# A relative-position bias built by broadcast matmuls and masked shifts instead of a trip through DRAM

**Profile.** How to read it: one execution, slowest core, us unless ns; L and a number is a source line. 1 busy time by engine, 2 the same in 40 slices (tenths; PEclk the granted TensorE clock), 3 DMA queues, 4 the chain that set the end, 5 groups by cost and what they waited for, 6 DMA issues and landing times.

```text
span 230.2 us, 2594 instructions; the slowest of 8 cores (226.8 to 230.2 us)
## 1 busy us (share of the span) xinstructions
PE 216.3 (94%) x1073; PEld 117.1 (51%) x1073; DVE 67.8 (29%) x131; ACT 55.6 (24%) x111; POOL 5.4 (2%) x12
## 2 busy tenths in 40 slices
PE   7999999999999999999999997999998999997671
PEld 7799988999933356453843332333223333332120
DVE  0379589910621127716441002020101001010001
ACT  2577498700500124322232121020001100101001
POOL 1000100010020000000000000000000000000000
PEclk9999888877888888888888888888888899999997
DMA  5999999999999999999999999999999999999851
GB/s 144 297 315 332 334 338 367 301 337 344 334 332 327 336 336 364 336 322 330 342 347 320 337 327 343 350 346 344 337 350 337 347 332 317 346 303 333 295 211 46
DMA packets 10053, 73.32 MB, mean 318 GB/s; under 512 B 1280, under 2 KB 2217, under 8 KB 3642
## 3 DMA queue, kind: packets, MB, share of 16 engines
q1 hardware_dynamic: 9792, 72.98, 94.6%
q10 hardware_dynamic: 250, 0.18, 0.3%
HBM read 72.88 MB, written 0.27 MB: 318 GB/s over the span
## 4 chain that ended last, share of the span: by engine, by line
PE 70%; DMA 26%; DVE 1%; issue 1%; ACT 0%; POOL 0%; POOLq 0%; DVEq 0%; SPq 0%
PE ps L439 28%; DMA ring<-w_down 18%; PE ps L459 7%; PE ps L461 7%; PE ps L460 7%; DMA ring<-w_up 4%; DMA ring<-w_last 3%; PE ps L496 3%; PE ps L503 2%; PE ps L765 2%; PE ps L751 1%; PE ps L710 1%; PE ps L641 1%; PE ps L579 1%; PE ps L453 1%
## 5 line engine op out<-in xcount | busy, mean ns | idle before, releaser
L439 PE MATMUL ps<-ring,own 128*64 128x512 f32 x128 | 35.6, 705 | 0.0
L439 PE MATMUL ps<-ring,h2T 128*64 128x512 f32 x128 | 31.7, 649 | 0.3 <-issue 0.3
L439 PE MATMUL ps<-ring,uT 128*64 128x512 f32 x96 | 23.1, 630 | 1.9 <-DMA ring<-w_down 1.2
L439 PEld LDWEIGHTS ps<-ring,h2T 128*64 128x64 f32 x128 | 9.6, 146 | 19.0 <-issue 19.0
L439 PEld LDWEIGHTS ps<-ring,own 128*64 128x64 f32 x128 | 9.5, 155 | 18.9 <-issue 18.8
L1292 DVE TENSOR_SCALAR u<-ps,rs 128x512 f32<-128x512 f32 x4 | 3.0, 751 | 43.8 <-PE ps L439 43.8
L439 PEld LDWEIGHTS ps<-ring,uT 128*64 128x64 f32 x96 | 7.0, 143 | 16.3 <-issue 13.7
L1014 ACT ACTIVATE uT<-ps 128x512 f32<-128x512 f32 x4 | 2.4, 597 | 52.9 <-PE ps L824 52.9
L1040 DVE TENSOR_TENSOR w_lo<-ring,w_hi 128x1024 fp32r<-128x1024 f32 (+1 forms) x12 | 13.4, 1154 | 4.0 <-ACT w_hi L872 3.9
L439 PE MATMUL ps<-ring,oT 128*64 128x512 f32 x48 | 13.3, 705 | 0.5 <-issue 0.5
L872 ACT ACTIVATE w_hi<-ring 128x1024 fp32r<-128x1024 f32 (+1 forms) x12 | 11.5, 997 | 8.5 <-PE ps L461 5.3
(11 more groups left out here) (223 smaller groups left out, 282.2 us busy)
## 6 DMA issues: line engine op xcount, KB each, us to landing
ring<-w_up SPq DMA_DIRECT2D x16, 1024.0 KB, 13.5
ring<-w_down SPq DMA_DIRECT2D x14, 1024.0 KB, 10.2
ring<-w_gate SPq DMA_DIRECT2D x6, 2048.0 KB, 21.5
ring<-w_o SPq DMA_DIRECT2D x3, 2048.0 KB, 26.9
ring<-w_q SPq DMA_DIRECT2D x2, 2048.0 KB, 16.3
ring<-w_out SPq DMA_DIRECT2D x2, 2048.0 KB, 22.2
ring<-w_mv SPq DMA_DIRECT2D x2, 1024.0 KB, 16.6
xT<-xT SPq DMA_DIRECT2D x2, 1024.0 KB, 20.8
```

The source lines that it names most:

```text
L439: ins = pe.matmul(acc[TOK * half:TOK * half + TOK, :], act_of(k), w[:, k, HALF * half:HALF * half + HALF], start=first and k == 0, stop=la ...
```

**Starting point.**

- median of 3 executions: 230.04 us (229.39 to 230.46)
- profiled execution, device time: 232.04 us
- its span, slowest core: 230.2 us (cores 226.8 to 230.2)
- TensorE busy: 216.3 us, 94%
- VectorE, ScalarE busy: 67.8 us, 55.6 us
- GpSimd busy: 5.4 us, 12 instructions
- DMA moved: 73.32 MB, 318 GB/s over the span
- mean granted clock of TensorE, median of each die: 0.990, 0.864

**Computes.**

```python
def swa_attention(q, k, v, rel_bias, sinks):      # 8 heads, 2 kv groups, window 128
    ...
    qi = jnp.arange(BLOCK)[:, None]
    kj = jnp.arange(2 * BLOCK)[None, :]
    dist = qi + BLOCK - kj
    bias = rel_bias.astype(jnp.float32)[t5_bucket(dist)]     # depends on q - k alone
    bias = jnp.transpose(bias, (2, 0, 1)).reshape(G, R, BLOCK, 2 * BLOCK)
    band = (dist >= 0) & (dist < WINDOW)
    ...
    s = jnp.where(valid[None, :, None, None], s + bias, -jnp.inf)
    ...
```

**Patch.** The bias matmul runs 16 times, for 4 heads of a group and 4 blocks of 32 partitions: its weights are one head's column of the table, broadcast to 32 columns, so all 32 partitions of a block hold the same row, 223 values wide; blocks 1 and 3 start 32 values later. ScalarE copies the two banks into `bias`, now after its split of weights 2. GpSimd then shifts the rows in five steps, by 16, 8, 4, 2 and 1 values: one operation multiplies the shifted tile by a mask of the partitions that move, one multiplies the tile in place by the mask of those that stay, one adds the two. The tile is 4 x 223 values a partition, and each step makes it narrower. GpSimd also adds the key mask, which VectorE did. The DRAM scratch tensor, its write and the two gathers are gone, and so are the twenty matmuls on ones behind the bias matmul. The masks are ten more columns of `tab`.

```diff
@@ -91,8 +91,9 @@
           + [(3 * D + HALF * n, 3 * D + HALF * n + HALF, [(3, cols)]) for n, cols in enumerate(LAST_COLS)]]
 
 
-C_ID, C_TRI, C_KCOS, C_KSIN, C_QCOS, C_QSIN, C_PARTS, C_HALVES, C_END = np.cumsum(
-    [0, P, TOK, KT * 16, KT * 16, 16, 16, 3, 2]).tolist()
+C_ID, C_TRI, C_KCOS, C_KSIN, C_QCOS, C_QSIN, C_PARTS, C_HALVES, C_MOVE, C_STAY, C_END = np.cumsum(
+    [0, P, TOK, KT * 16, KT * 16, 16, 16, 3, 2, 5, 5]).tolist()
+SHIFTS, WIDE = 5, 3 * TOK + 31
 
 GM = 32
 G_ATTN, G_MEM, G_Q, G_KV, G_MLP, G_END = np.cumsum([0, KD, KD, 2, 1, KD]).tolist()
@@ -167,8 +167,10 @@
         rep_m, _ = sb("rep_m", M)
         own = sb("own", KD * TOK)[0].rearrange("p (k n) -> p k n", k=KD)
         x_own, _ = sb("x_own", HALF)
-        kvs = sb("kvs", 2 * 2 * GS * DS)[0].rearrange("p (t n) -> p t n", t=2)
+        kvs, kvs_at = sb("kvs", 2 * 2 * GS * DS)
+        kvs = kvs.rearrange("p (t n) -> p t n", t=2)
         ckv = sb("ckv", KT * KVL)[0].rearrange("p (t n) -> p t n", t=KT)
+        shifted = sb("shifted", RS * WIDE, kvs_at)[0].rearrange("p (r n) -> p r n", r=RS)
         kr = sb("kr", KT * ROPE)[0].rearrange("p (t f n) -> p t f n", t=KT, f=2)
         ckvT_hi, ckvT_at = sb("ckvT_hi", S, None, F32R)
 
@@ -178,7 +180,7 @@
         kpe_hi, _ = sb("kpe_hi", S, mT_at + 4 * HALF, F32R)
         qpe_hi, _ = sb("qpe_hi", HA * TOK, mT_at + 4 * HALF * 2, F32R)
         qpeT = sb("qpeT", HA * TOK, mT_at + 4 * HALF * 3, F32R)[0].rearrange("p (j n) -> p j n", j=4)
-        bias = sb("bias", RS * KW)[0].rearrange("p (r n) -> p r n", r=RS)
+        bias = sb("bias", RS * WIDE)[0].rearrange("p (r n) -> p r n", r=RS)
 
         qsm, merge_at = over("qsm", HALF)
         cq, _ = over("cq", P)
@@ -249,9 +251,6 @@
             return ps[:, 512 * n + lo:512 * n + hi]
 
 
-        skew = nc.dram_tensor("skew", [HS, DIST], F32)
-
-
         slot_in = [sem(f"slot_in{n}") for n in range(SLOTS)]
         half_in = [sem(f"half_in{n}") for n in range(SLOTS)]
         last_in = [[sem(f"last_in{n}_{k}") for k in range(len(PIECES[n]))] for n in range(2)]
@@ -371,11 +370,6 @@
             sp.dma_start(sinks, a["sinks"]).then_inc(late_in, 16)
             sp.wait_ge(mss_ready, 1)
             load(4)
-            sp.wait_ge(rows_out, 16)
-
-            for g in range(GS):
-                sp.dma_start(bias[TOK * g:TOK * g + TOK, :, :],
-                             bass.AP(skew, RS * g * DIST, [[1, TOK], [DIST, RS], [1, KW]])).then_inc(bias_in, 16)
             load(6)
             sp.wait_ge(xss_ready, 1)
             load(5)
@@ -416,6 +410,26 @@
                 pool.tensor_tensor(buf, buf, neg_half[0:rows, :].broadcast_to([rows, n]), ALU.pow).then_inc(step, 1)
 
             rsqrt(st["rs_m"], mrs_step)
+            pool.wait_ge(rows_copied, 2)
+            pool.wait_ge(tab_in, 16)
+            width = WIDE
+            for n in range(SHIFTS):
+                by = 16 >> n
+                width -= by
+                if n:
+                    pool.wait_ge(shift_step, 3 * n)
+                pool.tensor_scalar(shifted[:, :, 0:width], bias[:, :, by:by + width], tab[:, C_MOVE + n:C_MOVE + n + 1], None,
+                                   ALU.mult).then_inc(shift_step, 1)
+                pool.wait_ge(shift_step, 3 * n + 1)
+                pool.tensor_scalar(bias[:, :, 0:width], bias[:, :, 0:width], tab[:, C_STAY + n:C_STAY + n + 1], None,
+                                   ALU.mult).then_inc(shift_step, 1)
+                pool.wait_ge(shift_step, 3 * n + 2)
+                pool.tensor_tensor(bias[:, :, 0:width], bias[:, :, 0:width], shifted[:, :, 0:width],
+                                   ALU.add).then_inc(shift_step, 1)
+            pool.wait_ge(shift_step, 3 * SHIFTS)
+            pool.wait_ge(mask_step, 1)
+            pool.tensor_tensor(bias[:, :, 0:OWN], bias[:, :, 0:OWN],
+                               mla_mask[:, 0:OWN].unsqueeze(1).broadcast_to([P, RS, OWN]), ALU.add).then_inc(bias_done, 1)
             rsqrt(st["rs_x"], xrs_step)
             rsqrt(st["rs_kv"], kvrs_step)
             rsqrt(st["rs_q"], cqrs_step)
@@ -495,12 +509,14 @@
             for _ in range(20):
                 pe.matmul(bank(0, 0, P), ones, ones, start=True, stop=True)
             pe.wait_ge(rel_in, 48)
-            pe.matmul(bank(7), ones[0:1, :], seen[0:1, :], start=True, stop=True).then_inc(seen_ready, 1)
-            pe.matmul(bank(6, 0, DIST)[0:HS, :], rel[0:BUCKETS + 1, :], hot[0:BUCKETS + 1, :],
-                      start=True, stop=True).then_inc(rows_ready, 1)
-
-            for _ in range(20):
-                pe.matmul(bank(0, 0, P), ones, ones, start=True, stop=True)
+            pe.matmul(bank(1), ones[0:1, :], seen[0:1, :], start=True, stop=True).then_inc(seen_ready, 1)
+            for r in range(RS):
+                for q in range(4):
+                    head = RS * (q // 2) + r
+                    last = pe.matmul(bank(6 + r // 2, 256 * (r % 2), 256 * (r % 2) + WIDE)[32 * q:32 * q + 32, :],
+                                     rel[0:BUCKETS + 1, head:head + 1].broadcast_to([BUCKETS + 1, 32]),
+                                     hot[0:BUCKETS + 1, 32 * (q % 2):32 * (q % 2) + WIDE], start=True, stop=True)
+            last.then_inc(rows_ready, 1)
 
             for n in range(2):
                 for i in range(2):
@@ -543,7 +559,7 @@
             last.then_inc(own_turned, 1)
 
 
-            pe.wait_ge(rows_copied, 1)
+            pe.wait_ge(rows_copied, 2)
             pe.wait_ge(mask_step, 1)
             for n in range(4, 2 * SPLIT):
                 for t in range(KT):
@@ -884,11 +900,11 @@
             split_w(1)
             for j in range(2):
                 act.activation(sq_m[:, 4 * j:4 * j + 4, :], mT[:, 4 * j:4 * j + 4, :], ACT.Square).then_inc(msq_done, 1)
+            split_w(2)
             act.wait_ge(rows_ready, 1)
-            act.activation(rows_sb[0:HS, :], bank(6, 0, DIST)[0:HS, :], ACT.Copy).then_inc(rows_copied, 1)
-            act.wait_ge(rows_copied, 1)
-            act.dma_start(skew.ap(), rows_sb[0:HS, :]).then_inc(rows_out, 16)
-            split_w(2)
+            for n in range(2):
+                act.activation(bias[:, 2 * n:2 * n + 2, :], bank(6 + n).rearrange("p (r n) -> p r n", r=2)[:, :, 0:WIDE],
+                               ACT.Copy).then_inc(rows_copied, 1)
             split_w(3)
 
             def square_x(j):
@@ -1063,7 +1079,7 @@
             split_w(1)
 
             dve.wait_ge(seen_ready, 1)
-            dve.tensor_copy(mla_mask, bank(7)).then_inc(mask_step, 1)
+            dve.tensor_copy(mla_mask, bank(1)).then_inc(mask_step, 1)
             dve.wait_ge(msq_done, 2)
             fold(sq_m, madd_done)
             split_w(2)
@@ -1122,10 +1138,7 @@
             dve.wait_ge(rowhi_done, 1)
             parts(vec_parts, vec, vec_hi, 0).then_inc(rowlo_done, 1)
 
-            dve.wait_ge(bias_in, 32)
-            dve.tensor_tensor(bias[:, :, 0:OWN], bias[:, :, 0:OWN],
-                              mla_mask[:, 0:OWN].unsqueeze(1).broadcast_to([P, RS, OWN]),
-                              ALU.add).then_inc(bias_done, 1)
+            dve.wait_ge(bias_done, 1)
             KV_BANK = [6, 7, 0, 1]
             for t in range(KT):
                 dve.wait_ge(*(whole("w_kv") if t == KT - 1 else (kv_ready, t + 1)))
@@ -1176,8 +1189,8 @@
             dve.wait_ge(ss_ready, 1)
             dve.wait_ge(bias_done, 1)
             for n in range(2):
-                dve.scalar_tensor_tensor(p_swa[:, 2 * n:2 * n + 2, :].rearrange("p r n -> p (r n)"), bank(n, 0, 2 * KW),
-                                         DS ** -0.5, bias[:, 2 * n:2 * n + 2, :].rearrange("p r n -> p (r n)"),
+                dve.scalar_tensor_tensor(p_swa[:, 2 * n:2 * n + 2, :], bank(n, 0, 2 * KW).rearrange("p (r n) -> p r n", r=2),
+                                         DS ** -0.5, bias[:, 2 * n:2 * n + 2, 0:KW],
                                          ALU.mult, ALU.add).then_inc(ss_added, 1)
             dve.wait_ge(ss_added, 2)
             dve.tensor_reduce(st["mx_s"], p_swa, AX_X, ALU.max).then_inc(sw_step, 1)
@@ -1322,6 +1335,9 @@
         tab[:, C_PARTS + n] = np.where(low, -1.0, 0.0)
     for half in range(2):
         tab[:, C_HALVES + half] = row % 2 == half
+    for n in range(SHIFTS):
+        tab[:, C_MOVE + n] = row % 32 & 16 >> n != 0
+        tab[:, C_STAY + n] = 1 - tab[:, C_MOVE + n]
     return tab
 
 
```

More of the change, by code:

```diff
@@ L126, in hybrid_layer @@
         sq_m = sb("sq_m", KD * M, sq_at - 4 * PANEL)[0].rearrange("p (k n) -> p k n", k=KD)
-        rows_sb, _ = sb("rows_sb", DIST)
         gm, gm_at = sb("gm", GM + KD * M)
@@ L268, in hybrid_layer @@
         ones_set = sem("ones_set")
-        rows_ready, rows_copied, rows_out, bias_in, bias_done = (
-            sem("rows_ready"), sem("rows_copied"), sem("rows_out"), sem("bias_in"), sem("bias_done"))
+        rows_ready, rows_copied, shift_step, bias_done = (
+            sem("rows_ready"), sem("rows_copied"), sem("shift_step"), sem("bias_done"))
```

**After the run.** The change makes the kernel slower by 6.8%.

What follows compares the result with a forecast made beforehand. The prediction took the DMA stream to bound the kernel: 230.0 us less 1.7 us for the two gathers gives 228.3 us, with GpSimd's added work within the slack. The range was 226.8 to 230.6 us.

Steps and rivals of the forecast that it cites:

- The stream bounds the kernel, and the two gathers cost it 1.7 us: DMA stream: removing two 192 KB gathers saves 1.7 us, up to 2.1 us, or 1.2 us by bytes alone.
- The dropped warm-up matmuls lie off the path: TensorE: leaving out the warm-up matmuls does not change the kernel's time.
- GpSimd takes VectorE's time or one and a half times it, 16.5 to 25 us, and ends between 44 and 53 us: GpSimd: 15 shift operations and the mask add, sized by VectorE's 0.69 us for 512 values, starting at about 27.7 us.
- The slack is 5 us: GpSimd makes rs_x at 50.6 us; TensorE's spread of it feeds VectorE only at 57.3 us, leaving some 5 us.
- The way to a slower kernel: GpSimd needs three times VectorE's time, 50 us; rs_x 27 us late, about 240 us; slower by over 0.5%: chance 0.12.
- What delays TensorE a little vanishes in the queue: TensorE: its late work waits for panels, so a small delay should not lengthen the kernel; no size given.

**Why the prediction was wrong.**

The main cause: in GpSimd's program order the chain of 15 shifts and the mask add, 42.5 us long, stands ahead of the inverse square root rs_x, which starts at 70.8 us instead of 50.6 us. TensorE stops 13.8 us for it in the middle of w_kv and is done with w_kv at 77.9 us instead of 60.4 us. The loads that wait for that go out as much later, and the DMA stream, which bounds the kernel, runs dry for 14 us. Two kernels show it that differ by the place of that instruction alone, both with separate SBUF for the shifted tile and without VectorE's wait for the bias ahead of kvs. With rs_x behind the chain the time was 1.066 (1.062 to 1.071) of that before; with rs_x inside the chain, behind its eighth operation, it was 1.006 (1.003 to 1.009). The changed kernel itself, with that one instruction moved and nothing else, took 232.1 us instead of 246.6 in the one execution that counts.

Point by point:

- "The stream bounds the kernel, and the two gathers cost it 1.7 us": right as far as is shown. With the gathers, the scratch and the twenty matmuls gone and the shifts left out, the kernel took 0.993 (0.990 to 0.995) of the time before, 1.7 us less. No run takes out the gathers alone.
- "The dropped warm-up matmuls lie off the path": right. Put back, they moved the ratio from 0.993 to 0.995, within its interval.
- "GpSimd takes VectorE's time or one and a half times it, 16.5 to 25 us, and ends between 44 and 53 us": wrong, and this is the step that failed. The term was sized by another engine's row, with a factor of one and a half that no row gave. It measured 42.5 us (28.3 to 70.8 us), 2.6 times 16.5. Two things are in it. Alone, GpSimd needs 2.2 us for a mask product of 768 values and 1.8 us for the add: the 15 operations sum to 32.6 us where the chain ran at a time when VectorE was mostly idle. In the change, the first eight of them beside a busy VectorE, they summed to 40.1 us. The first was the larger error: started at 28.3 us without VectorE beside it, the chain would by these rows have ended near 63 us (an estimate: with mask add and gaps it took 34.8 us there), 10 us behind the range.
- "The slack is 5 us": about right. rs_x started 20.2 us late and TensorE stopped for 13.8 us. The way to a slower kernel was named, with three times VectorE's time an operation, rs_x 27 us late and 240 us as the time. Its mechanism is the one that happened, and it was given too small a chance. Its price was too low: rs_x came only 20 us late, and the kernel took 246.6 us.
- "What delays TensorE a little vanishes in the queue": wrong for a stop that holds back loads. With rs_x early and VectorE still held at the bias, TensorE stopped for 8.5 us behind w_kv, and the DMA engines stayed at a share of 0.99; the one execution that counts took 232.1 us beside 231.1. The stop of 13.8 us inside w_kv came while only two panels were in the queue. They ended at 66 us, and the next were issued at 77.9 us. Of the 20 us by which rs_x was late, some 16 reached the end.
- Not in the prediction: GpSimd slows VectorE too. Rows of VectorE's timeline before:

```profile
29.71 0.29 DVE L1089 COPY own<-xT 128x256 f32<-128x256 f32 x1
...
34.11 1.96 DVE L1040 TENSOR_TENSOR w_lo<-ring,w_hi 128x832 fp32r<-128x832 f32 x2
35.99 1.28 DVE L1046 TENSOR_TENSOR kmT<-ps,rep_m 128x512 f32<-128x512 f32 x2
...
40.16 4.28 DVE L1054 TENSOR_TENSOR sq_x<-sq_x 128x2048 f32<-128x2048 f32 x3
```

The same operations after, with the shifts beside them:

```profile
30.35 0.97 DVE L1105 COPY own<-xT 128x256 f32<-128x256 f32 x1
...
35.25 3.74 DVE L1056 TENSOR_TENSOR w_lo<-ring,w_hi 128x832 fp32r<-128x832 f32 x2
38.91 1.27 DVE L1062 TENSOR_TENSOR kmT<-ps,rep_m 128x512 f32<-128x512 f32 x2
...
43.68 6.43 DVE L1070 TENSOR_TENSOR sq_x<-sq_x 128x2048 f32<-128x2048 f32 x3
50.04 1.95 DVE L1056 TENSOR_TENSOR w_lo<-ring,w_hi 128x832 fp32r<-128x832 f32 x2
```

The copy, the w_lo at 35 us and the fold (the additions that sum the squares of x), which read SBUF alone, grow from 0.29 to 0.97, from 1.96 to 3.74 and from 4.28 to 6.43 us; kmT, with one operand in PSUM, does not (1.28, 1.27). The Trainium skill has the rule, in "SBUF — State Buffer", under "Who interferes with whom": a VectorE instruction with two SBUF inputs, or in a two-port mode, contends with a GpSimd instruction that reads SBUF, and one with at most one SBUF input outside those modes does not. These four rows agree with it. Not every meeting costs VectorE: the next w_lo (50.04 us) took 1.95 us as before, while GpSimd's operation at 50.99 us took 3.62 us (2.24 us in the kernel with the shifts behind rs_x), and a copy at 40.11 us kept its 0.28 us. What the slowing costs in the end is bounded by two runs, not isolated. With the shifts beside VectorE and rs_x inside the chain the ratio was 1.006; with the shifts behind rs_x, the same in number and size, it was 0.995. That is 1.1%, about 2.5 us, but rs_x, rs_kv and rs_q stand elsewhere too. The stream makes most of it plausible: near 50 us it loses 3.2 us in the first (111 and 295 GB/s for 340 in two stretches of 4 us) and 0.9 us in the second, where VectorE's fold was not slowed. Of the first gap in the change as made, 2.4 us near 52 us, up to 0.9 us may thus come of the missing gathers and not of the slowing.

One more loss is in the 14 us. TensorE, idle from 58 us, was granted 0.50, its lower level of 1.2 GHz, from 62 to 80 us, also for the rest of w_kv, which then took 5.4 us (72.5 to 77.9) where it took 3.3 us before (57.1 to 60.4) at a granted clock of 0.81.

**What to carry to other kernels.**

Work given to an idle engine also stands in that engine's program order: look at what comes behind it, when its input is ready and which loads hang on it, and put the short instruction that others wait for ahead of the long chain. Size the work by rows of the engine that will do it, and where there is none allow for more than twice VectorE's time: by VectorE's rows the 15 shifts were put at 15.8 us, and GpSimd took 32.6 us with VectorE mostly idle and 40.1 us in the change. A stop of TensorE that holds back the next loads is hidden only as long as the queue lasts, here until 66 us for two panels issued at 52 us; read which panel's use releases the next issue. A transfer taken out of the stream can leave a gap if the next load is not yet released, here 0.9 us in one profile: look for it where the transfer stood.

**What the runs showed of the hardware.**

- GpSimd on fp32 tiles of 128 x 768, with VectorE idle: 2.21 us for a product with a mask of one value a partition, 1.80 us for the sum of two tiles. The form with one tensor input was the slower one.
- Either engine can pay when both work in SBUF: GpSimd's first shift operation took 2.37 us alone and 4.33 us beside VectorE, whose w_lo of that moment kept its 2.36 us; VectorE's fold of squares took 4.28 us alone and 6.43 us beside GpSimd.
- A granted clock of 0.85 or of 1.00 from 14 to 20 us left no difference in the end that can be told (0.993 and 0.995 of the time before). The granted clock of the whole kernel told little of the span: in the kernel before, cores granted 0.86 to 0.92 spanned 228.3 us in the mean and those granted 0.98 or more 228.0 us; with the shifts behind rs_x it was 227.3 us (0.85 to 0.87) and 226.1 us (0.95 to 0.98).
